# Feed-forward weight chunks of a hybrid encoder block: high and low parts in two pieces, with a signal each, from the fourth chunk on

## The chip, the cores and the metric

The kernel runs as one program on the eight cores of one Trainium2 chip. Each core owns 128 of the 1024 tokens and works without any exchange with the others; all eight read the same feed-forward weights from memory. The metric is the device time in microseconds (us) of the slowest core. TensorE is PE in the profile, VectorE is DVE, ScalarE is ACT, GpSimd is POOL, and SyncE is SP, whose queue issues the transfers that matter here.

## What is computed

The reference is one encoder layer: a norm, one input projection, an RWKV-7 recurrence beside a sliding-window attention, an output projection with a residual, and then the part that the change touches, a dense feed-forward network with a residual, and a last norm.

```python
D_MODEL = 1024
SEQ = 1024
D_FF = -(-8 * D_MODEL // (3 * 256)) * 256        # 2816
...
        x = x + mix @ w_out[l]
        h = rmsnorm(x, norm_ffn_g[l])
        gate, up = jnp.split(h @ w_gate_up[l], 2, axis=-1)
        x = x + (jax.nn.silu(gate) * up) @ w_down[l]
    return rmsnorm(x, norm_final_g)
```

## The kernel before

The program has three stages: input projection and norms, recurrence with attention and the output projection, and the feed-forward network (the functions named `stage3_...`). Every engine has its own list of instructions, written out by hand in the order in which it runs; semaphores tie the lists together. Nothing is scheduled by a planner.

A large product in float32 is made of three matmuls in a faster format. Each operand is split into a high part (the value rounded to that format) and a low part (what the rounding left), and `thrice` adds high x high, high x low and low x high.

The feed-forward weights come in 17 chunks, numbered f = 0 to 16. Chunks 0 to 10 are 256 gate and 256 up columns each (`gate_up`); chunks 11 to 15 are four rows of 128 of the down matrix, all 1024 columns wide (`down`), and chunk 16 is the last two rows. A chunk is 128 x 4096 values (2 MB), the last one half of that. A chunk goes through four engines:

- SP issues its transfer into one of five buffers `f_raw` (`load_chunk`), as soon as PE is done with chunk f - 5.
- ACT copies it to a high part in one of three buffers `f_hi` (`chunk_high`), once it has landed and PE is done with chunk f - 3. The signal is the semaphore `s_fhi`.
- DVE subtracts the high part from the raw values and leaves the low part `f_lo` in the place of the raw values (`chunk_low`). The signal is `s_flo`. Chunk 1 alone has its low part made by POOL, with the semaphore `s_flop`.
- PE waits for the low part (`ready`) and runs 24 matmuls with 512 columns each (12 for the last chunk). For a down chunk it first makes all k rows of the left half of the output (`half` 0), then the same rows for the right half.

Between chunks PE transposes the hidden values of the chunk before (`hidden_across`, tile `hid`), for which DVE and ACT make `hid`, `sil`, `hThi` and `hTlo`, each in its own place between the chunks: in the loop over f, ACT runs `sil` of chunk f, `hThi` of f - 1 and then `chunk_high(f + 3)`; DVE runs `hid` of f, `hTlo` of f - 1 and then `chunk_low(f + 3)`. After the last matmul of each output half come the residual, the norm and the store.

In the listing, `CH` is 4096, `PIECE` is 2048, `NGU` is 11 and `RAW` holds the five places of `f_raw`.

Of the kernel before, what the change touches and what calls it, by code (L numbers as in the profile page):

```python
# [7 lines left out]
ALU = mybir.AluOpType  # L8
ACT = mybir.ActivationFunctionType
AX_X = mybir.AxisListType.X  # L10
F32 = mybir.dt.float32
# [10 lines left out]
KD = D // P  # L22
# [20 lines left out]
NGU = FF // GUC  # L43
# [47 lines left out]
def hybrid_block(nc, x_t, x_own, par_in, w_in, w0, w_up, a_up, g_up, sinks, w_out, w_gu, w_down, norm_final_g,  # L91
# [3 lines left out]
    def sem(name):  # L95
        return root.enter_context(nc.semaphore(name))
# [11 lines left out]
    with root:  # L108
# [119 lines left out]
        PIECE = CH // 2  # L228
        RAW = [(8, 24), (104, 140), (16, 32), (112, 148), (124, 132)]

        def pieces(name, dt=F32):
            return [at(f"{name}{i}", a, [P, 2, (b - a) * 256], dt)[:, :, 0:PIECE] for i, (a, b) in enumerate(RAW)]

        fraw, flo = pieces("f_raw"), pieces("f_lo", F32R)
# [666 lines left out]
        s_fl, s_fhi, s_flo, s_flop = [sem(f"f_landed{i}") for i in range(len(RAW))], sem("f_hi"), sem("f_lo"), sem("f_lo_pool")  # L901
# [4 lines left out]
        def chunk_done(eng, f):  # L906

            if f < NGU:
                B.result(eng, ("gu", f))
            else:  # L910
                eng.wait_ge(s_dn, f - NGU + 1)

        def columns(f):
            return CH if f < NGU else len(DOWN[f - NGU]) * D

        def high_pieces(f):
            return fhi[f % len(fhi)][:, :].rearrange("p (a c) -> p a c", a=2)

        def load_chunk(sp, f):
# [14 lines left out]
            else:  # L934
                first, a = DOWN[f - NGU][0] // 2, len(DOWN[f - NGU]) // 2
                sp.dma_start(fraw[i][:, 0:a, :], w_down[first:first + a].rearrange("a p c -> p a c")).then_inc(s_fl[i], 16)

        def chunk_high(act, f):
            i, n = f % len(RAW), columns(f)
            act.wait_ge(s_fl[i], 16 * (f // len(RAW)) + 16)  # L940
            if f >= len(fhi):
                chunk_done(act, f - len(fhi))
            elif f == 2:
                B.result(act, ("out", 1))
            a = n // PIECE
            act.activation(high_pieces(f)[:, 0:a, :], fraw[i][:, 0:a, :], ACT.Copy).then_inc(s_fhi, 1)  # L946

        def chunk_low(eng, f, signal):

            i, n = f % len(RAW), columns(f)  # L950
            a, c = n // PIECE, slice(0, PIECE)
            eng.wait_ge(s_fhi, f + 1)
            eng.tensor_tensor(flo[i][:, 0:a, c], fraw[i][:, 0:a, c], high_pieces(f)[:, 0:a, c].bitcast(F32), ALU.subtract  # L953
                              ).then_inc(signal, 1)

# [457 lines left out]
        def residual_across(pe, g):  # L1415

            pe.wait_ge(s_x1, g + 1)
            b = B.claim(pe, ("h2", g), g)
            for j in range(4):
                mm = pe.transpose(b[:, j * P:(j + 1) * P], x1[:, (4 * g + j) * P:(4 * g + j + 1) * P], ident)  # L1420
            B.done(mm, ("h2", g))
# [233 lines left out]
        def stage2_vector(dve):  # L1655
# [159 lines left out]
            B.emptied(dve, "ot")  # L1815
            dve.tensor_tensor(mix[:, 0:NP, :], mix[:, 0:NP, :], mixb[:, :, :], ALU.add).then_inc(s_mixed, 1)
            chunk_low(dve, 0, s_flo)

        def stage3_tensor(pe):

            def thrice(o, xhi, xlo, f, c, first, last):
                i = f % len(RAW)
                hi = fhi[f % len(fhi)][:, c]
                lo = flo[i][:, c.start // PIECE, c.start % PIECE:c.start % PIECE + HALF]
                for n, (x, w) in enumerate(((xhi, hi), (xhi, lo), (xlo, hi))):
                    mm = pe.matmul(o, x, w, start=first and n == 0, stop=last and n == 2)  # L1828
                return mm

            def ready(f):
                pe.wait_ge(s_flo, f if f else 1)
                if f:
                    pe.wait_ge(s_flop, 1)

            def gate_up(f):
                ready(f)
                b = B.claim(pe, ("gu", f), 2 + f % 3)
                for k in range(KD):
                    if f == 0:  # L1840
                        if k == 2:
                            residual_across(pe, 1)
                        pe.wait_ge(s_h2lo, k + 1)
                    mm = thrice(b[:, :], h2hi[:, k, :], h2lo[:, k, :], f, slice(k * HALF, (k + 1) * HALF), k == 0, k == KD - 1)
                B.done(mm, ("gu", f))

            def hidden_across(f):
                b = B.claim(pe, ("ht", f), f % 2)
                pe.wait_ge(s_hid, f + 1)
                for j in range(2):  # L1850
                    mm = pe.transpose(b[:, j * P:(j + 1) * P], hid[:, f % 2, j * P:(j + 1) * P], ident)
                B.done(mm, ("ht", f))

            def down(m, half):
                f = NGU + m
                for n, k in enumerate(DOWN[m]):
                    if half == 0:
                        B.emptied(pe, ("ht", k // 2))
                    c = slice(n * D + half * HALF, n * D + half * HALF + HALF)
                    mm = thrice(bank[6 + half][:, :], hThi[:, k, :], hTlo[:, k, :], f, c, k == 0, k == KF - 1)  # L1860
                return mm

            gate_up(0)
            for f in range(1, NGU):
                gate_up(f)
                hidden_across(f - 1)
            for half in range(2):
                B.claim(pe, ("down", half), 6 + half)
            for m in range(len(DOWN)):
                ready(NGU + m)  # L1870
                mm = down(m, 0)
                if m == len(DOWN) - 1:
                    B.done(mm, ("down", 0))
                    B.done(down(m, 1), ("down", 1))
                else:
                    down(m, 1).then_inc(s_dn, 1)
                if m == 0:
                    hidden_across(NGU - 1)
# [10 lines left out]
        def stage3_gpsimd(pool):  # L1889
            def root(n):  # L1890

                pool.tensor_scalar(ms[:, n:n + 1], ms[:, n:n + 1], EPS, None, ALU.add).then_inc(s_rs, 1)

            def power(n):
                pool.tensor_tensor(ms[:, n:n + 1], ms[:, n:n + 1], expo[:, 0:1], ALU.pow).then_inc(s_rs, 1)

            chunk_low(pool, 1, s_flop)
            pool.wait_ge(s_flop, 1)
            pool.wait_ge(s_ss, 1)
            root(0)  # L1900
            pool.wait_ge(s_rs, 1)
            power(0)
            pool.wait_ge(s_rs, 2)
            pool.wait_ge(s_ss, 2)
            root(1)
            pool.wait_ge(s_rs, 3)
            pool.wait_ge(s_ss, 3)
            pool.tensor_tensor(ms[:, 1:2], ms[:, 1:2], ms[:, 2:3], ALU.add).then_inc(s_rs, 1)
            pool.wait_ge(s_rs, 4)
            power(1)  # L1910

        def stage3_scalar(act):
            for f in range(2):
                chunk_high(act, f)
            for g in range(2):
                b = B.result(act, ("h2", g))
                for j in range(4):
                    k = 4 * g + j
                    act.activation(h2hi[:, k, :], b[:, j * P:(j + 1) * P], ACT.Copy, scale=par[:, R_N2 + k:R_N2 + k + 1]
                                   ).then_inc(s_h2, 1)  # L1920
            act.activation(sqs[:, :], x1[:, :], ACT.Square, scale=D ** -0.5, accum_out=ms[:, 0:1]).then_inc(s_ss, 1)
            chunk_high(act, 2)

            def hidden_high(f):
# [3 lines left out]
            for f in range(NGU):  # L1928
                b = B.result(act, ("gu", f))
                if f == 0:  # L1930
                    act.wait_ge(s_rs, 2)
                if f >= 2:
                    act.wait_ge(s_hid, f - 1)
                act.activation(sil[:, f % 2, :], b[:, 0:GUC], ACT.Silu, scale=ms[:, 0:1]).then_inc(s_sil, 1)
                if f:
                    hidden_high(f - 1)
                chunk_high(act, f + 3)
# [12 lines left out]
        def stage3_vector(dve):  # L1950
            dve.wait_ge(s_xo, 16)
            for g in range(2):
# [10 lines left out]
                dve.wait_ge(s_h2lo, 4 * g + 4)  # L1963
                dve.sem_inc(free[g], 1)
            chunk_low(dve, 2, s_flo)

            def hidden_low(f):
# [106 lines left out]
```

## Time and profile before

| what | value |
|---|---|
| median of 2 runs | 447.63 us (446.18 and 449.08) |
| profiled execution, its own time | 448.93 us |
| its span on the slowest core (core 5) | 447.0 us |
| spans of the eight cores | 439.8 to 447.0 us |
| PE busy | 415.6 us, 93% of the span |
| DVE busy | 299.9 us, 67% |
| ACT busy | 223.7 us, 50% |
| POOL busy | 49.4 us, 11% |

Busy time is what the engine spent in instructions; it is an average over stages whose limits differ. The feed-forward stage is the last 105 us of the span, and every question about this change is a question about those. A time of a row is in us from the start of the span.

### The profile page before, as it was taken

What the parts mean: (1) busy time and instruction counts of PE and PEld (TensorE: products, weight loads), DVE (VectorE), ACT (ScalarE), POOL (GpSimd) and SP (SyncE); (2) the same over time, 40 slices, a digit from 0 to 9 for tenths busy, and PEclk for the clock granted to TensorE, in tenths of its full rate; (3) what the DMA queues carried; (4) which work ended last, traced back from release to release, by engine and by line L of the source; (5) the groups of instructions that cost most, each with busy time, mean ns of one, the idle gap of its engine ahead of it and who ended that gap; (6) DMA issues with size and microseconds to landing.
All of it is one profiled execution on the core that took longest, in us unless ns stands there. A gap on an engine that the chain in (4) does not pass through costs nothing.

```text
span 447.0 us, 9526 instructions; the slowest of 8 cores (439.8 to 447.0 us)
## 1 busy us (share of the span) xinstructions
PE 415.6 (93%) x3974; PEld 339.6 (76%) x3974; DVE 299.9 (67%) x472; ACT 223.7 (50%) x359; POOL 49.4 (11%) x38
## 2 busy tenths in 40 slices
PE   0999999999899998999999998899999999999993
PEld 0877867777688887999999887788655788887772
DVE  1895852285979956566778796636046699888762
ACT  3963455576542571323345325241265977776531
POOL 2240000062733000001000000000007100000000
PEclk9999999999999998999999999699999999999998
DMA  8952010101045367636452227399991599999801
GB/s 210 317 188 94 0 48 1 47 1 47 1 100 154 84 148 211 141 127 136 145 121 62 56 61 181 99 246 285 342 328 50 194 301 335 341 336 344 310 4 48
DMA packets 62922, 69.77 MB, mean 156 GB/s; under 512 B 43552, under 2 KB 52896, under 8 KB 58912
## 3 DMA queue, kind: packets, MB, share of 16 engines
q1 hardware_dynamic: 62880, 69.16, 52.0%
q8 instruction: 32, 0.52, 0.6%
q14 instruction: 10, 0.08, 0.1%
HBM read 62.23 MB, written 6.82 MB: 154 GB/s over the span
## 4 chain that ended last, share of the span: by engine, by line
PE 62%; DVE 14%; DMA 10%; ACT 7%; issue 5%; SPq 1%; POOLq 0%; DVEq 0%; POOL 0%; ACTq 0%
PE bank L1828 13%; PE bank L326 13%; PE bank L1156 7%; PE bank L1141 4%; DMA f_raw<-in_w_down 4%; PE bank L993 3%; PE bank L1303 2%; PE bank L1203 2%; PE bank L1209 2%; DMA w_raw<-in_w_in 2%; PE bank L1368 2%; PE bank L336 2%; PE bank L341 2%; ACT f_hi L946 2%; DVE LM L1087 1%
## 5 line engine op out<-in xcount | busy, mean ns | idle before, releaser
L953 DVE TENSOR_TENSOR f_lo<-f_raw,f_hi 128x4096 fp32r<-128x4096 f32 (+1 forms) x16 | 68.5, 4289 | 12.7 <-ACT f_hi L946 12.7
L326 PE MATMUL bank<-hhi,w_hi 128*128 128x512 f32 x144 | 63.6, 442 | 12.0 <-DVE hlo L731 12.0
L946 ACT ACTIVATE f_hi<-f_raw 128x4096 fp32r<-128x4096 f32 (+1 forms) x17 | 59.8, 3529 | 13.6 <-DMA f_raw<-in_w_down 11.6
L326 PE MATMUL bank<-hhi,w_lo 128*128 128x512 f32 x144 | 56.8, 395 | 0.0
L326 PE MATMUL bank<-hlo,w_hi 128*128 128x512 f32 x144 | 56.7, 394 | 0.0
L326 PEld LDWEIGHTS bank<-hhi,w_hi 128*128 128x128 f32 x144 | 27.5, 191 | 19.2 <-DVE hlo L731 12.8
L1828 PE MATMUL bank<-f_hi,h2hi 128*128 128x512 f32 x88 | 35.4, 402 | 0.4 <-DVE h2lo L1961 0.3
L1828 PE MATMUL bank<-f_hi,h2lo 128*128 128x512 f32 x88 | 34.4, 391 | 0.0
L1828 PE MATMUL bank<-f_lo,h2hi 128*128 128x512 f32 x88 | 34.3, 390 | 0.0
L326 PEld LDWEIGHTS bank<-hlo,w_hi 128*128 128x128 f32 x144 | 27.6, 192 | 6.0 <-issue 1.9
L326 PEld LDWEIGHTS bank<-hhi,w_lo 128*128 128x128 f32 x144 | 27.3, 190 | 6.0
L1141 PE MATMUL bank<-x_last,w_own 128*128 128x129 f32 (+2 forms) x176 | 26.7, 295 | 1.8 <-DVE kk L1670 1.8
L1141 PEld LDWEIGHTS bank<-x_last,w_own 128*128 128x128 f32 x176 | 22.8, 192 | 2.7 <-DVE kk L1670 1.9
L1653 DVE COPY_PREDICATED Ts<-cst,bank 128x128 f32<-128x128 uint32 x32 | 9.1, 295 | 21.9 <-PE bank L1156 21.8
L953 POOL TENSOR_TENSOR f_lo<-f_raw,f_hi 128x4096 fp32r<-128x4096 f32 x1 | 9.7, 9688 | 125.1 <-ACT f_hi L946 125.1
L561 POOL TENSOR_TENSOR ab<-kkn,ab 128x512 f32<-128x512 f32 x8 | 13.6, 1695 | 70.1 <-DVE kkn L794 67.5
L1156 PE MATMUL bank<-X,NB 64*64 64x64 f32 x512 | 19.7, 227 | 1.4 <-DMA X<-inv_scratch 1.2
L1546 ACT ACTIVATE XT<-bank 128x256 f32<-128x256 f32 x32 | 12.3, 389 | 17.4 <-PE bank L1156 16.2
L1828 PEld LDWEIGHTS bank<-f_hi,h2hi 128*128 128x128 f32 x88 | 16.5, 188 | 4.6 <-issue 0.9
L1156 PEld LDWEIGHTS bank<-X,NB 64*64 64x64 f32 x512 | 17.6, 139 | 3.1 <-issue 2.3
L1828 PE MATMUL bank<-f_hi,hThi 128*128 128x512 f32 x44 | 17.7, 402 | 1.8 <-DVE f_lo L953 1.8
L1828 PEld LDWEIGHTS bank<-f_hi,h2lo 128*128 128x128 f32 x88 | 16.5, 188 | 3.6
(245 smaller groups left out, 861.1 us busy)
## 6 DMA issues: line engine op xcount, KB each, us to landing
f_raw<-in_w_gu SPq DMA_DIRECT2D x11, 2048.0 KB, 12.5
f_raw<-in_w_down SPq DMA_DIRECT2D x5, 2048.0 KB, 15.9
w_own<-in_w_in SPq DMA_DIRECT2D x11, 512.0 KB, 6.8
w_raw<-in_w_in SPq DMA_DIRECT2D x9, 512.0 KB, 4.4
xin<-in_x_t SPq DMA_DIRECT2D x8, 512.0 KB, 11.8
n_scratch<-NB SPq DMA_DIRECT2D x8, 512.0 KB, 4.3
wo<-in_w_out SPq DMA_DIRECT2D x2, 2048.0 KB, 14.4
X<-inv_scratch SPq DMA_DIRECT2D x16, 128.0 KB, 3.8
```

The costliest lines, as they stand in the source:

```text
L326: mm = pe.matmul(o, w[s][:, k, :], x[:, q, k, :], start=k == 0 and n == 0, stop=k == KD - 1 and n == 2)
L336: B.done(pe.matmul(bank[b][:, :], wad[:, t * P:(t + 1) * P], w_upz[:, :], start=True, stop=True), ("sg", t))
L341: B.done(pe.matmul(bank[b][:, :], a_upz[:, p * P:(p + 1) * P], wad[:, c.start * P:c.stop * P], start=True, stop=True), ("a", n))
L561: pool.tensor_tensor(ab[:, c, p, :], kkn[:, c, p, :], ab[:, c, p, :], ALU.mult).then_inc(s_b, 1)
L946: act.activation(high_pieces(f)[:, 0:a, :], fraw[i][:, 0:a, :], ACT.Copy).then_inc(s_fhi, 1)
L953: eng.tensor_tensor(flo[i][:, 0:a, c], fraw[i][:, 0:a, c], high_pieces(f)[:, 0:a, c].bitcast(F32), ALU.subtract).then_inc(signal, 1)
L993: mm = pe.matmul(bank[b][:, p * P:(p + 1) * P], src[r, t, p, :], other[r, :], start=p == 0, stop=p == NP - 1, skip_group_check=True)
L1141: mm = pe.matmul(bank[7][:, c], own_raw[place(j)][:, k, :], xown[:, k, c], start=k == 0, stop=k == KD - 1)
L1156: mm = pe.matmul(b[r, j * HD:(j + 1) * HD], lhs(4 * g + j, r), rhs(4 * g + j, r), start=j == 0, stop=j == 3, skip_group_check=True)
L1546: B.read(act.activation(dst, b[rows, 0:n], ACT.Copy), job)
L1653: B.read(dve.copy_predicated(halves(m[:, 4 * g:4 * g + 4, :], n, 0), mask, halves(b, n, 0)), ("t", n, g, t))
L1828: mm = pe.matmul(o, x, w, start=first and n == 0, stop=last and n == 2)
```

## The change

From chunk 3 on, `chunk_high` makes the high part in two instructions of 128 x 2048 instead of one of 128 x 4096, each with its own count on `s_fhi`; `chunk_low` does the same for the low part, waits for the matching half of the high part, and counts `s_flo` once for each half. Chunk 16, which is half as large, has one piece. PE waits for the first half ahead of a chunk and for the second half where it first needs it: ahead of the fifth of the eight k blocks of a gate and up chunk, and ahead of the third of the four k rows of a down chunk. Chunks 0 to 2 keep one piece. Transfers, buffers and the arithmetic stay as they are.

```diff
+        WHOLE = 3
...
+        def parts_of(f):
+            a = columns(f) // PIECE
+            return [slice(0, a)] if f < WHOLE else [slice(q, q + 1) for q in range(a)]
+
+        def parts_before(f):
+            return sum(len(parts_of(g)) for g in range(f))
...
         def chunk_high(act, f):
...
-            a = n // PIECE
-            act.activation(high_pieces(f)[:, 0:a, :], fraw[i][:, 0:a, :], ACT.Copy).then_inc(s_fhi, 1)
+            for q in parts_of(f):
+                act.activation(high_pieces(f)[:, q, :], fraw[i][:, q, :], ACT.Copy).then_inc(s_fhi, 1)
 
         def chunk_low(eng, f, signal):
 
             i, n = f % len(RAW), columns(f)
-            a, c = n // PIECE, slice(0, PIECE)
-            eng.wait_ge(s_fhi, f + 1)
-            eng.tensor_tensor(flo[i][:, 0:a, c], fraw[i][:, 0:a, c], high_pieces(f)[:, 0:a, c].bitcast(F32), ALU.subtract
-                              ).then_inc(signal, 1)
+            c = slice(0, PIECE)
+            for j, q in enumerate(parts_of(f)):
+                eng.wait_ge(s_fhi, parts_before(f) + j + 1)
+                eng.tensor_tensor(flo[i][:, q, c], fraw[i][:, q, c], high_pieces(f)[:, q, c].bitcast(F32), ALU.subtract
+                                  ).then_inc(signal, 1)
...
-            def ready(f):
-                pe.wait_ge(s_flo, f if f else 1)
-                if f:
-                    pe.wait_ge(s_flop, 1)
+            def ready(f, q):
+                if q < len(parts_of(f)):
+                    pe.wait_ge(s_flo, parts_before(f) + q if f else 1)
+                    if f:
+                        pe.wait_ge(s_flop, 1)
 
             def gate_up(f):
-                ready(f)
                 b = B.claim(pe, ("gu", f), 2 + f % 3)
                 for k in range(KD):
+                    if k % (KD // 2) == 0:
+                        ready(f, k // (KD // 2))
...
             def down(m, half):
                 f = NGU + m
                 for n, k in enumerate(DOWN[m]):
+                    if half == 0 and n % 2 == 0:
+                        ready(f, n // 2)
...
             for m in range(len(DOWN)):
-                ready(NGU + m)
                 mm = down(m, 0)
```

In the listings below, `f_hi_149`, `_150`, `_151` are the three buffers of the high part, `f_raw_139` to `_143` and `f_lo_144` to `_148` the five buffers of the raw values and of the low part. On ACT, before, the end of its list holds the high parts of chunks 13 to 16:

```order
L946 ACTIVATE f_hi_150<-f_raw_142 128x4096 [waits bank_full3,f_landed3]
L946 ACTIVATE f_hi_151<-f_raw_143 128x4096 [waits ffn_down,f_landed4]
L1926 ACTIVATE hThi<-bank 128x256 [waits bank_full0]
L946 ACTIVATE f_hi_149<-f_raw_139 128x4096 [waits ffn_down,f_landed0]
L946 ACTIVATE f_hi_150<-f_raw_140 128x2048 [waits ffn_down,f_landed1]
```

and the same place of the changed program:

```order
L955 ACTIVATE f_hi_150<-f_raw_142 128x2048 [waits bank_full3,f_landed3]
L955 ACTIVATE f_hi_150<-f_raw_142 128x2048
L955 ACTIVATE f_hi_151<-f_raw_143 128x2048 [waits ffn_down,f_landed4]
L955 ACTIVATE f_hi_151<-f_raw_143 128x2048
L1939 ACTIVATE hThi<-bank 128x256 [waits bank_full0]
L955 ACTIVATE f_hi_149<-f_raw_139 128x2048 [waits ffn_down,f_landed0]
L955 ACTIVATE f_hi_149<-f_raw_139 128x2048
L955 ACTIVATE f_hi_150<-f_raw_140 128x2048 [waits ffn_down,f_landed1]
```

Only the first piece of a chunk waits; the second follows it. DVE's list changes in the same way, with a wait for `s_fhi` ahead of both pieces, and no other instruction changes its place. On PE, before, the start of chunk 13 (left half, first three k rows; the third k row's wait for `bank_free1` is that for the hidden values):

```order
L1828 MATMUL bank<-f_hi_150,hThi 128x512 [waits bank_free0,f_lo_pool,f_lo]
L1828 MATMUL bank<-f_lo_147,hThi 128x512
L1828 MATMUL bank<-f_hi_150,hTlo 128x512
L1828 MATMUL bank<-f_hi_150,hThi 128x512 [waits bank_free0]
...
L1828 MATMUL bank<-f_hi_150,hThi 128x512 [waits bank_free1]
```

and in the changed program:

```order
L1838 MATMUL bank<-f_hi_150,hThi 128x512 [waits bank_free0,f_lo_pool,f_lo]
L1838 MATMUL bank<-f_lo_147,hThi 128x512
L1838 MATMUL bank<-f_hi_150,hTlo 128x512
L1838 MATMUL bank<-f_hi_150,hThi 128x512 [waits bank_free0]
...
L1838 MATMUL bank<-f_hi_150,hThi 128x512 [waits bank_free1,f_lo_pool,f_lo]
```

The wait ahead of the chunk now asks for the first half, and the third k row has a wait of its own for the second half.

## Rows read from the trace of the kernel before

**Rows 1.** The chain that ended last, core 5: start us, us, what.

```profile
395.16 5.47 PE bank L1828 x24
...
400.85 5.48 PE bank L1828 x24
...
406.35 16.99 DMA f_raw<-in_w_down
...
423.37 3.64 ACT f_hi L946
...
427.02 4.44 DVE f_lo L953
...
431.50 7.13 PE bank L1828 x30
```

**Rows 2.** Busy time by stretch, core 5: us, five engines, PEclk, DMA share, GB/s.

```profile
412.30:418.20 5.90, 5.88 (x26) 4.59 (x26) 4.10 (x2) 3.21 (x2) 0.00 (x0) 1.00 1.01 335
```

**Rows 3.** Timeline of PE, core 5: start us, us, instruction, [idle before, releaser].

```profile
346.56 0.39 PE L1828 MATMUL bank<-f_hi,h2hi 128*128 128x512 f32 x1
...
406.53 0.47 PE L1828 MATMUL bank<-f_hi,hThi 128*128 128x512 f32 x1
...
411.87 0.39 PE L1828 MATMUL bank<-f_hi,hTlo 128*128 128x512 f32 x1
412.32 0.41 PE L1851 MATMUL bank<-cst,hid 128*128 128x128 f32 x2
...
417.81 0.39 PE L1828 MATMUL bank<-f_hi,hTlo 128*128 128x512 f32 x1
419.00 0.50 PE L1828 MATMUL bank<-f_hi,hThi 128*128 128x512 f32 x1 [0.80 <-DVE f_lo L953]
419.34 0.40 PE L1828 MATMUL bank<-f_lo,hThi 128*128 128x512 f32 x1
...
424.37 0.39 PE L1828 MATMUL bank<-f_hi,hTlo 128*128 128x512 f32 x1
425.32 0.50 PE L1828 MATMUL bank<-f_hi,hThi 128*128 128x512 f32 x1 [0.56 <-DVE f_lo L953]
...
430.69 0.39 PE L1828 MATMUL bank<-f_hi,hTlo 128*128 128x512 f32 x1
```

**Rows 4.** Instructions on the tile f_hi, core 5: ns min/median/max, first and last start, forms.

```profile
L946 ACT ACTIVATE f_hi<-f_raw x17: 1897/3634/3649, 330.6 to 426.9; 128x4096 fp32r<-128x4096 f32 x16, 128x2048 fp32r<-128x2048 f32 x1
L953 DVE TENSOR_TENSOR f_lo<-f_raw,f_hi x16: 2284/4425/4427, 334.2 to 431.4; 128x4096 fp32r<-128x4096 f32 x15, 128x2048 fp32r<-128x2048 f32 x1
```

**Rows 5.** Timeline of ACT, core 5, chunks 13 to 16.

```profile
410.86 3.63 ACT L946 ACTIVATE f_hi<-f_raw 128x4096 fp32r<-128x4096 f32 x1 [2.97 <-DMA f_raw<-in_w_down]
...
417.19 3.62 ACT L946 ACTIVATE f_hi<-f_raw 128x4096 fp32r<-128x4096 f32 x1 [2.69 <-DMA f_raw<-in_w_down]
...
423.37 5.43 ACT L946 ACTIVATE f_hi<-f_raw 128x4096 fp32r<-128x4096 f32 x2 [2.29 <-DMA f_raw<-in_w_down]
```

**Rows 6.** Timeline of DVE, core 5, low parts of chunks 4, 5, and 15 with 16.

```profile
360.52 4.41 DVE L953 TENSOR_TENSOR f_lo<-f_raw,f_hi 128x4096 fp32r<-128x4096 f32 x1
...
365.88 4.42 DVE L953 TENSOR_TENSOR f_lo<-f_raw,f_hi 128x4096 fp32r<-128x4096 f32 x1
...
427.02 6.63 DVE L953 TENSOR_TENSOR f_lo<-f_raw,f_hi 128x4096 fp32r<-128x4096 f32 x2 [1.42 <-ACT f_hi L946]
```

**Rows 7.** Spans of the two slowest cores, with their mean granted clock.

```profile
core 2: 445.7 us, clock 0.985
...
core 5: 447.0 us, clock 0.986
```

**Rows 8.** Timeline of PE on core 2, ahead of chunk 12 and ahead of chunk 14.

```profile
413.06 0.41 PE L1851 MATMUL bank<-cst,hid 128*128 128x128 f32 x2 [0.33 <-DVEq L1982]
...
424.02 0.39 PE L1828 MATMUL bank<-f_hi,hTlo 128*128 128x512 f32 x1
424.77 0.50 PE L1828 MATMUL bank<-f_hi,hThi 128*128 128x512 f32 x1 [0.37 <-DVE f_lo L953]
```

## The prediction

> **What bounds the kernel now.** I read the chain that ended last first, then the timeline of PE between its pieces, then those of ACT and DVE, and last the same on the second slowest core. On core 5 the chain runs through the matmuls of the gate and up chunks without a gap until 406.3 us, and then leaves PE: a transfer of down weights ends at 423.37, ACT's copy of chunk 15 takes 3.64, DVE's subtraction 4.44, and only then do PE's last 30 matmuls of the left half run, from 431.50 to 438.64 [rows 1]. So PE sees a full chunk 8.13 us after it has landed, and in that time most of PE's work on the chunk before is done too.
>
> The timeline of PE shows what this costs. It stops three times for `f_lo`: ahead of chunks 13, 14 and 15, between the matmul that starts at 417.81 and the one at 419.00, between 424.37 and 425.32, and between 430.69 and 431.50 [rows 1, 3]. A chunk of 24 matmuls takes 5.48 us, 0.228 for each start [rows 1], so the three stops lose 0.96, 0.72 and 0.58. After a stop the next start comes after 0.34 instead of 0.23 (419.00 to 419.34), 0.11 more each time. The chunks themselves arrive every 6.2 to 6.3 us (410.86, 417.19, 423.37, where ACT's idle time ends with the transfer) [rows 5], with the transfer engines fully busy (share 1.01, 335 GB/s) and PE's granted clock at 1.00, the 2.4 GHz level [rows 2].
>
> **The change part by part.** *ACT.* A half takes 1.90 us where the whole takes 3.63, and low halves take 2.28 where the whole takes 4.43; chunk 16 shows both [rows 4]. Two copies in a row overlap: 3.64 and the half of chunk 16 take 5.43 together, so the second half adds 1.79 [rows 1, 5]. A split copy is then 1.90 + 1.79 = 3.69, 0.05 more than before. On DVE 4.43 and a half take 6.63 [rows 6], so a half behind another adds 2.20, and a split subtraction is 2.28 + 2.20 = 4.48, again 0.05 more. The wait that now stands ahead of DVE's second piece holds only that piece and the `hid` and `hTlo` behind it, which stood behind the whole subtraction before.
>
> *From landing to PE.* First half: 1.90 for ACT, 0.02 until DVE starts (427.00 to 427.02 before), 2.28 for DVE, 0.04 until PE starts: 4.24 us after landing, where the whole chunk took 8.13. Second half: DVE's second piece ends 2.20 later, so 6.44. PE needs it after six matmuls, 1.37 us into the chunk.
>
> *Where PE's stops go.* I take the landings as they are, since nothing of the change touches the transfers or the signal that frees `f_raw` for them until PE itself is earlier, and the transfer engines have no free time then. On core 5 a small loss goes first: `hid` is made behind the whole `chunk_low` on DVE, and PE's transposes ahead of chunk 12 wait for it (the step from 411.87 to 412.32 is 0.45 where 0.23 is usual) [rows 3]. With the subtraction done 8.13 - 6.44 = 1.7 us sooner, `hid` is ready in time: 0.22. So chunk 13 can start at 417.81 + 0.23 - 0.22 = 417.82; its first half is there at 410.86 + 4.24 = 415.10 and its second at 417.30. Chunk 14 follows at 417.82 + 5.47 = 423.29; its halves are there at 421.43 and 423.63, and the second is needed at 424.66. Chunk 15 follows at 428.76; its halves are there at 427.61 and 429.81, and the second is needed at 430.13. Chunk 16's high part waits for chunk 13 on PE (423.3) and for ACT (427.1), and DVE makes its low part by about 432.0; PE reaches it at 434.2. Nothing stops PE any more, though the last margin is only 0.3. Chunk 15 moves from 431.50 to 428.76, and the 0.11 of its slow start goes too: 2.85 us on core 5. The tail behind the last matmul (447.0 less 438.64, 8.36 us) is not touched, so core 5 ends at 447.0 - 2.9 = 444.1 [rows 1, 7].
>
> *The other cores.* The metric is the slowest of eight. Core 2 ends at 445.7 [rows 7] and has less to give: PE waits 0.33 ahead of chunk 12 for `hid`, and 0.75 - 0.23 + 0.11 = 0.63 ahead of chunk 14; from there its matmuls run through to the end [rows 8]. That is 0.96, so core 2 ends at 444.7 and is the slowest then. It entered the stage later and is bound by PE itself; no earlier piece helps that. The sum for the metric is 447.0 - 444.7 = 2.3 us. The profiled execution took 448.93 by its own time, 1.9 more than its span; it would take 446.6. It lies 1.3 above the median of the two runs, so against the median I say 447.63 - 2.3 = **445.3 us**.
>
> *The new waits on PE.* There are 13, one in the middle of each of chunks 3 to 15. Nothing is queued behind them but PE's own matmuls; ACT's next copies and SP's next loads wait for those. A wait that is already met costs nothing inside chunk 0, where the first matmul of a k block waits for `h2lo`: 0.39 us, as any other [rows 3]. At the head of a chunk, where the wait asks for three semaphores, a matmul takes 0.47, 0.08 more (at 406.53) [rows 3]. The bounds are 0 and 13 x 0.08 = 1.0 us. I take 0, by the row that is also in the middle of a chunk, and keep 1.0 for the range.
>
> **The rivals.** *The transfers set the end.* The stage loads without a pause, and if each chunk's landing decided when PE may run, chunk 15 would start at 427.61 instead of 431.50, and core 2's chunk 14 would move by the same 3.9 us: 447.63 - 3.9 = 443.7. Against it: with the stops closed, PE has no free time left ahead of chunk 15, so it can't start there. The Trainium skill, Perfetto Trace Analysis, section Identifying the Most-Contended Engine, tells the reader to work on the resource with the highest use, for transfers by bandwidth; with HBM Reference, section Specifications, which gives about 358 GB/s for each core when both of a pair load, the 335 GB/s here would make it the transfers, so the rule speaks for 443.7, while the trace has PE as busy as they are.
>
> *The waits cost what the dearest row says.* Then 1.0 of the 2.3 us is lost on PE, since core 2 is bound there: 446.3. For it: two semaphores are asked for at each new place. Against it: the row in chunk 0.
>
> *Slower: DVE becomes the bound of the gate and up chunks.* DVE starts a low part every 5.36 us there (360.52, 365.88), back to back [rows 6], and PE a chunk every 5.69 (395.16 to 400.85) [rows 1]. The slack is 0.33 for each chunk. If the split costs DVE more, PE loses the excess on each of the chunks 3 to 11, nine of them; the gain of 2.3 is eaten at an excess of 0.26, so at 0.59 for each split. At 1.0 the price is 9 x 0.67 = 6.0, and the time 447.63 - 2.3 + 6.0 = 451.3. Against it: the rows say 0.05. The Trainium skill, Perfetto Trace Analysis, section Optimizing Scalar/DVE Operations, advises larger operations where an engine is saturated, as each pays about 60 ns on DVE and 93 on ScalarE; DVE is nearly saturated here, so this rule speaks against the change, but its 0.06 would leave the slack standing, as the 0.05 of the rows does.
>
> *It doesn't act.* If PE's waits are met no sooner than before, because the halves come too late for some reason that the rows don't show (a late signal, a copy that holds back the other engine), the stops stay and the time is 447.6.
>
> **How the numbers follow.** I give the forecast 0.55, the transfers 0.07, the dear waits 0.20, the slow DVE 0.06 and no action 0.12. The two runs lie 1.45 to either side of their median, so the forecast alone spans 443.9 to 446.7. The range goes down to 442.7, for the transfers' 443.7 with part of that scatter, and up to 448.2, for no action with 0.6 of it. Two per cent, about what a measurement of this kernel can tell from no change, is 9 us; all the stops of PE in this stretch together are far from that. Faster by over 2% gets 0.02, slower 0.02, within 2% 0.96.
>
> **What would show it.** ACT should show two copies of about 1.90 us for each chunk from chunk 3 on, and DVE two of 2.28. The chunks should land as often as before. PE should run from the gate and up chunks to the last down matmul with no stop for `f_lo` of more than a tenth of a us, and the chain should stay on PE there, with no transfer in it. A matmul in the middle of a chunk should still start 0.23 after the one before. The slowest core should be one that entered the stage late. The forecast is wrong if PE still stops ahead of chunk 15 (the margin of 0.3), if a step of 0.3 appears at every new wait, or if the landings themselves move.

## The result and the profile after

| what | before | after |
|---|---|---|
| median of all runs | 448.89 us (42 runs) | 445.48 us (43 runs, 442.93 to 495.82) |
| ratio after to before | | 0.9941, 95% interval 0.9925 to 0.9957 |
| profiled execution, its own time | 448.93 us | 445.32 us |
| span of the slowest core | 447.0 us (core 5) | 443.5 us (core 7) |

The changed kernel is faster by 0.59% (0.43 to 0.75), which is 2.6 us of 447.63 (1.9 to 3.4) and well inside the two per cent of the prediction. In some executions the cores of one die show a lower granted clock and the time is longer; the ratios here leave those out, the medians don't.

The slowest core is now core 7. The chain that ended last on it answers to [rows 1] (start us, us, what):

```profile
400.64 5.47 PE bank L1838 x24
...
406.34 5.47 PE bank L1838 x24
411.81 0.22 PE bank L1863 x2
412.03 23.16 PE bank L1838 x102
...
435.29 0.70 DVE x L2006
```

The transfer, the copy and the subtraction have left the chain. From the transposes ahead of chunk 12 the last 102 matmuls run as one piece, 0.227 us for each start, up to the residual `x` that ends the stage. The timeline of PE on core 7 shows the three places where core 5 stopped for `f_lo` [rows 3], and the step into the transposes ahead of chunk 12:

```profile
411.42 0.39 PE L1838 MATMUL bank<-f_hi,hTlo 128*128 128x512 f32 x1
411.65 0.38 PE L1863 MATMUL bank<-cst,hid 128*128 128x128 f32 x2
411.79 0.48 PE L1838 MATMUL bank<-f_hi,hThi 128*128 128x512 f32 x1
...
417.11 0.39 PE L1838 MATMUL bank<-f_hi,hTlo 128*128 128x512 f32 x1
417.34 0.39 PE L1838 MATMUL bank<-f_hi,hThi 128*128 128x512 f32 x1
...
422.55 0.39 PE L1838 MATMUL bank<-f_hi,hTlo 128*128 128x512 f32 x1
422.78 0.39 PE L1838 MATMUL bank<-f_hi,hThi 128*128 128x512 f32 x1
...
427.99 0.39 PE L1838 MATMUL bank<-f_hi,hTlo 128*128 128x512 f32 x1
428.22 0.39 PE L1838 MATMUL bank<-f_hi,hThi 128*128 128x512 f32 x1
...
429.35 0.39 PE L1838 MATMUL bank<-f_hi,hTlo 128*128 128x512 f32 x1
429.58 0.39 PE L1838 MATMUL bank<-f_hi,hThi 128*128 128x512 f32 x1
```

Chunks 13, 14 and 15 start at 417.34, 422.78 and 428.22, each 0.23 after the matmul before and 5.44 after the chunk before. The last pair is the middle of chunk 15 (428.22 and six matmuls of 0.227 give 429.58), where the new wait stands: again a step of 0.23 and a duration of 0.39.

ACT on core 7, chunks 13 to 16, answers to [rows 5], and the tile's groups (ns min/median/max, first and last start, forms) to [rows 4]:

```profile
409.83 3.72 ACT L955 ACTIVATE f_hi<-f_raw 128x2048 fp32r<-128x2048 f32 x2 [1.76 <-DMA f_raw<-in_w_down]
...
416.47 3.73 ACT L955 ACTIVATE f_hi<-f_raw 128x2048 fp32r<-128x2048 f32 x2 [2.91 <-DMA f_raw<-in_w_down]
...
421.44 5.53 ACT L955 ACTIVATE f_hi<-f_raw 128x2048 fp32r<-128x2048 f32 x3 [0.98 <-DMA f_raw<-in_w_down]
```

```profile
L955 ACT ACTIVATE f_hi<-f_raw x30: 1897/1917/3645, 330.4 to 425.1; 128x2048 fp32r<-128x2048 f32 x27, 128x4096 fp32r<-128x4096 f32 x3
...
L963 DVE TENSOR_TENSOR f_lo<-f_raw,f_hi x29: 2280/2283/4427, 334.1 to 427.8; 128x2048 fp32r<-128x2048 f32 x27, 128x4096 fp32r<-128x4096 f32 x2
```

DVE on core 7 answers to [rows 6]; the rows are the first `hid` of the stage, the low parts of chunks 4, 14 and of 15 with 16, and the residual:

```profile
354.00 0.48 DVE L1992 SCALAR_TENSOR_TENSOR hid<-bank,small,sil 128x256 f32<-128x256 f32 x1
...
360.08 4.48 DVE L963 TENSOR_TENSOR f_lo<-f_raw,f_hi 128x2048 fp32r<-128x2048 f32 x2
...
418.42 4.49 DVE L963 TENSOR_TENSOR f_lo<-f_raw,f_hi 128x2048 fp32r<-128x2048 f32 x2 [2.14 <-ACT f_hi L955]
...
423.39 6.70 DVE L963 TENSOR_TENSOR f_lo<-f_raw,f_hi 128x2048 fp32r<-128x2048 f32 x3
435.29 0.69 DVE L2006 TENSOR_TENSOR x<-bank,x 128x512 f32<-128x512 f32 x1 [5.20 <-PE bank L1838]
```

Chunk 14 landed at 416.47; its first half is complete at 418.42 + 2.28 = 420.70, its second at 418.42 + 4.49 = 422.91: 4.23 and 6.44 us after landing. A split copy takes 3.72 or 3.73, a split subtraction 4.48 or 4.49.

The first and the last of the rows on DVE give a measure that doesn't depend on when a core entered the stage: **the stage time**, from DVE's first `hid` to its first residual `x`. Core 5 before:

```profile
354.17 0.48 DVE L1979 SCALAR_TENSOR_TENSOR hid<-bank,small,sil 128x256 f32<-128x256 f32 x1
...
438.73 0.69 DVE L1993 TENSOR_TENSOR x<-bank,x 128x512 f32<-128x512 f32 x1 [5.08 <-PE bank L1828]
```

That is 84.56; core 7 after takes 81.29. Over the eight cores it was 82.56 (core 2) to 84.91 (core 0) before and is 81.29 to 81.34 after. The whole scatter is gone: every core runs the stage at PE's pace, with one stop of 0.6 ahead of the first transposes that all have in common, and the last to enter (core 7, at 354.00) is the last to end.

The landings did not move. On core 5 before, DVE makes the last `h2lo`, which is ahead of its first `hid`, at 345.35, and chunk 15 lands at 423.37 [rows 5], 78.02 later:

```profile
345.35 1.12 DVE L1961 SCALAR_TENSOR_TENSOR h2lo<-bank,par,h2hi 128x128 fp32r<-128x128 f32 x4 [2.06 <-ACT h2hi L1919]
```

The same core after:

```profile
342.64 1.12 DVE L1974 SCALAR_TENSOR_TENSOR h2lo<-bank,par,h2hi 128x128 fp32r<-128x128 f32 x4 [2.06 <-ACT h2hi L1932]
...
420.37 5.53 ACT L955 ACTIVATE f_hi<-f_raw 128x2048 fp32r<-128x2048 f32 x3 [2.62 <-DMA f_raw<-in_w_down]
```

That is 77.73, with a stage time of 81.33 instead of 84.56. Over the eight cores the mean of this time is 77.3 before and 76.9 after, 76.7 in `before_again` and 76.0 in `again`, while the stage time falls by 1.2 to 3.6.

### The profile page after: what moved, and what is told of

The parts are those of the page before. It is cut to its first block, busy times and chain, and to the rows that moved or that the text cites. A ratio compares the mean times of both kernels' runs of the same rounds, so it can differ in the third digit from the quotient of the medians.

```text
span 443.5 us, 9565 instructions; the slowest of 8 cores (436.7 to 443.5 us)
## 1 busy us (share of the span) xinstructions
PE 413.6 (93%) x3974; PEld 339.4 (77%) x3974; DVE 300.5 (68%) x485; ACT 224.7 (51%) x372; POOL 49.4 (11%) x38
## 4 chain that ended last, share of the span: by engine, by line
PE 74%; DVE 7%; DMA 7%; ACT 6%; issue 3%; SPq 1%; POOLq 0%; DVEq 0%; POOL 0%; ACTq 0%
PE bank L1838 18%; PE bank L326 15%; PE bank L1166 8%; PE bank L1151 5%; PE bank L1003 4%; DMA n_scratch<-NB 3%; PE bank L1313 2%; PE bank L1213 2%; PE bank L1219 2%; DMA w_raw<-in_w_in 2%; PE bank L336 2%; PE bank L341 2%; PE bank L1378 2%; PE bank L1356 2%; PE bank L1206 2%
## 5 line engine op out<-in xcount | busy, mean ns | idle before, releaser
L963 DVE TENSOR_TENSOR f_lo<-f_raw,f_hi 128x2048 fp32r<-128x2048 f32 (+1 forms) x29 | 69.4, 2433 | 8.6 <-ACT f_hi L955 8.3
L955 ACT ACTIVATE f_hi<-f_raw 128x2048 fp32r<-128x2048 f32 (+1 forms) x30 | 61.0, 2083 | 12.8 <-DMA f_raw<-in_w_down 9.2
L1166 PE MATMUL bank<-XT,Ts 64*64 64x64 f32 x512 | 19.3, 227 | 0.4 <-DVE Ts L1663 0.4
L1166 PE MATMUL bank<-X,NB 64*64 64x64 f32 x512 | 18.7, 221 | 1.0 <-DMA X<-inv_scratch 1.0
L1166 PEld LDWEIGHTS bank<-XT,Ts 64*64 64x64 f32 x512 | 17.1, 140 | 2.6 <-issue 0.9
```

Of the source, the lines that this page charges most:

```text
L955: act.activation(high_pieces(f)[:, q, :], fraw[i][:, q, :], ACT.Copy).then_inc(s_fhi, 1)
L963: eng.tensor_tensor(flo[i][:, q, c], fraw[i][:, q, c], high_pieces(f)[:, q, c].bitcast(F32), ALU.subtract).then_inc(signal, 1)
L1166: mm = pe.matmul(b[r, j * HD:(j + 1) * HD], lhs(4 * g + j, r), rhs(4 * g + j, r), start=j == 0, stop=j == 3, skip_group_check=True)
```

## The experiments

The intervals of the ratios are 0.3 to 1.6% wide, as much as the effects, so the readings below rest on the stage times, of one profiled execution each; the ratio stands beside them. For kernels that move the first `hid` itself, the time runs from the last row of `h2lo` on DVE (four instructions, from the first) to `x` (before 91.38 to 93.73, after 90.11 to 90.16).

| run | stage time over its cores, us | ratio to before (95%) |
|---|---|---|
| `again` | 81.29 to 81.33 | 0.9981 (0.9929 to 1.0034) |
| `before_again` | 82.23 to 84.90 | 0.9992 (0.9937 to 1.0047) |
| `down_only` | 81.30 to 81.33, one 81.84 | 0.9983 (0.9953 to 1.0012) |
| `gate_up_only` | 82.40 to 84.17 | 1.0002 (0.9987 to 1.0017) |
| `both_at_head` | 81.28 to 81.66 | 0.9931 (0.9898 to 0.9963) |
| `high_only` | 81.79 to 83.52 | 0.9995 (0.9969 to 1.0020) |
| `low_only` | 81.32 to 82.68 | 0.9952 (0.9894 to 1.0009) |
| `low_in_32` | 95.32 to 95.38, four 100.73 to 100.76 | 1.0266 (1.0186 to 1.0346) |
| `two_products` | 77.07 to 79.61 | 0.9859 (0.9810 to 0.9909) |
| `third_too`, from `h2lo` | 89.28 to 89.72 | 0.9962 (0.9928 to 0.9997) |
| `third_too_2`, from `h2lo` | 89.27 to 90.88 | 0.9933 (0.9875 to 0.9991) |
| `third_four`, from `h2lo` | 89.28 to 89.31, one 89.69 | 0.9935 (0.9872 to 0.9999) |

**`again` and `before_again`: the two kernels unedited, once more.**

> The changed kernel once more, as the yardstick of this group. Ratio to the kernel before 0.994, as measured. On every core the time from DVE's first hid to its first residual x is 81.3 us (82.6 to 84.9 before).

> The kernel before once more, with a profile, so that the stage times of this group have one of before beside them. Ratio 1.000, and 82 to 85 us from DVE's first hid to its first residual x, spread over the cores by when their chunks land.

The stage times repeat: at PE's pace on all cores with the change, scattered over 2.7 us without it. By the ratio `again` missed its 0.994, and its interval holds both that and 1. The waits of PE on core 6 of the kernel before (waiting line, releaser: us in total, times, longest) show a second kind of stop:

```profile
PE bank L1851 <- DVEq L1982: 1.9, 4, 0.6
PE bank L1828 <- DVE f_lo L953: 0.8, 2, 0.6
```

One of the four stops for `hid` (0.6) is ahead of the first transposes in the kernel before and in the changed one; the other three, 1.3 us together, are of the kind that the prediction counted on core 5 as 0.22. On core 6 they outweigh those for `f_lo`. The trace of the kernel before has them too: PE on core 0, with the longest stage time (84.91), ahead of chunk 11.

```profile
404.83 0.41 PE L1851 MATMUL bank<-cst,hid 128*128 128x128 f32 x2 [0.79 <-DVEq L1982]
```

**`down_only` and `gate_up_only`: which chunks matter.** The first keeps chunks 0 to 10 whole, the second the down chunks.

```diff
-        WHOLE = 3
+        WHOLE = NGU
```

```diff
-            return [slice(0, a)] if f < WHOLE else [slice(q, q + 1) for q in range(a)]
+            return [slice(0, a)] if f < WHOLE or f >= NGU else [slice(q, q + 1) for q in range(a)]
```

> Only the down chunks (11 to 16) are made in pieces. Theory (the gain is PE's stops for f_lo and for hid in the down chunks): nearly the same as the changed kernel, ratio 0.994, 81.3 to 81.5 us from hid to x. Rival (a part of the gain comes from the gate and up chunks, where low parts and hid come sooner): 0.996 to 0.998, 82 us or more.

> Only chunks 3 to 10 are made in pieces; the down chunks are whole. Theory: no gain, ratio 0.999 to 1.001, the three stops for f_lo stay, and 82.5 to 84.9 us from hid to x as before. Rival: 0.996 to 0.998, 82 us or so.

By the stage times the gain is in the down chunks. Pieces in the gate and up chunks alone leave the scatter of before; pieces in the down chunks alone bring 81.30 to 81.33 on seven cores. By the ratio `down_only` shows no clear gain (0.9983, up to 1.0012), no more than `again` beside it. On core 2 the timeline of PE has one stop:

```profile
395.05 0.41 PE L1863 MATMUL bank<-cst,hid 128*128 128x128 f32 x2 [0.30 <-DVEq L1995]
```

Chunk 10 landed late there (386.37), and `hid` of chunk 8 stood on DVE behind its whole low part. So the pieces of the gate and up chunks guard a margin, and brought nothing on the seven cores where the chunk was in time.

**`both_at_head`: the halves on ACT and DVE, but PE waits for both ahead of the chunk.**

```diff
-                if q < len(parts_of(f)):
-                    pe.wait_ge(s_flo, parts_before(f) + q if f else 1)
+                if q == 0:
+                    pe.wait_ge(s_flo, parts_before(f + 1) - 1 if f else 1)
```

> High and low parts in two pieces from chunk 3 on, but PE waits for both halves ahead of a chunk. Theory (two things shorten the way from landing to PE: 1.7 us by ACT and DVE working on one chunk at once, 2.2 more by PE starting on the first half): 6.44 us from landing to PE instead of 4.24; PE stops again for less than a us in all ahead of chunks 14 and 15 on the cores where they land late, 81.3 to 82.5 us from hid to x, against 81.3 and 82.6 to 84.9. Rival (PE's start on the first half is what closes the stops): 82.5 to 84 us.

Four cores stay at 81.3, four lose 0.15 to 0.35. On core 1 the timeline of PE shows it ahead of chunk 15:

```profile
421.38 0.39 PE L1838 MATMUL bank<-f_hi,hTlo 128*128 128x512 f32 x1
421.81 0.50 PE L1838 MATMUL bank<-f_hi,hThi 128*128 128x512 f32 x1
```

A step of 0.43 and the slow start behind it, 0.3 in all. In this execution the start on the first half is worth at most 0.35 us, and nothing on half of the cores; the overlap, which brings the whole chunk at 6.44 instead of 8.13, does nearly all. But chunk 15 landed here no later than 76.8 us after `h2lo`. In the changed kernel's own profile, where core 5 had it after 77.73, the early start did more. DVE's low part of chunks 15 and 16 and PE's start of chunk 15 there:

```profile
422.32 6.70 DVE L963 TENSOR_TENSOR f_lo<-f_raw,f_hi 128x2048 fp32r<-128x2048 f32 x3 [1.78 <-ACT f_hi L955]
```

```profile
425.73 0.39 PE L1838 MATMUL bank<-f_hi,hThi 128*128 128x512 f32 x1
```

The second half is complete at 422.32 + 4.49 = 426.81, so PE began 1.1 us ahead of it; by an estimate from these rows a wait for the whole would have cost that. On six of the eight cores PE began chunk 15 ahead of its second half, by 0.2 to 1.1 us. The overlap serves every chunk; the early start covers the ones that land latest.

**`high_only` and `low_only`: one engine's split at a time.** In the first DVE makes the low part in one instruction behind both high pieces, and PE waits for all of it ahead of the chunk; in the second ACT makes the high part in one, and DVE's two pieces wait for it, with PE starting on the first.

```diff
-            for j, q in enumerate(parts_of(f)):
-                eng.wait_ge(s_fhi, parts_before(f) + j + 1)
-                eng.tensor_tensor(flo[i][:, q, c], ...
+            a = n // PIECE
+            eng.wait_ge(s_fhi, parts_before(f + 1))
+            eng.tensor_tensor(flo[i][:, 0:a, c], ...
```

```diff
-            for q in parts_of(f):
-                act.activation(high_pieces(f)[:, q, :], fraw[i][:, q, :], ACT.Copy).then_inc(s_fhi, 1)
+            a = n // PIECE
+            act.activation(high_pieces(f)[:, 0:a, :], fraw[i][:, 0:a, :], ACT.Copy).then_inc(s_fhi, 1)
```

> ACT makes the high part in two pieces, but DVE makes the low part in one, behind both. Theory: no gain, 3.69 + 4.43 and the hand-overs, 8.2 us from landing to PE; 82.5 to 85 us from hid to x, ratio 0.999 to 1.001. Rival (ACT's pieces alone help, as sil and hThi get in earlier): 82 us or less.

> ACT makes the high part of a chunk in one piece, DVE the low part in two with a signal each, and PE starts on the first half. 3.64 + 2.28 and the hand-overs, 6.0 us from landing to PE for the first half and 8.2 for the second, which PE needs 1.4 us into the chunk, so as if the chunk were there after 6.8. Theory (each us off the way from landing to PE counts until the stops are closed; 8.1 leaves stops, 6.4 nearly none): 81.3 to 82.3 us from hid to x, between the kernel before and the changed one. Rival (only ACT and DVE at work on one chunk at once closes the stops): 82.3 us or more.

With ACT's split alone PE's waits on core 4 still have stops for `f_lo`:

```profile
PE bank L1838 <- DVE f_lo L963: 1.3, 2, 1.0
PE bank L1863 <- DVEq L1995: 0.6, 1, 0.6
```

Its stage times, 81.79 to 83.52, have a mean of 82.7, against 83.8 and 83.3 in the two profiles of the kernel before. With ratio 0.9995 no gain is shown, though the interval (down to 0.9969) leaves room for 1.4 us. With DVE's split alone, the stops for `f_lo` are gone on core 5, and those for `hid` remain:

```profile
PE bank L1863 <- DVEq L1995: 1.5, 2, 0.9
```

Without the 0.6 ahead of the first transposes that is 0.9 in one stop. By the durations, DVE there ends the first half 3.65 + 2.28 = 5.9 us after landing and the second at 3.65 + 4.50 = 8.2, as late as the whole before, and `hid` and `hTlo` stand behind it. So an early signal for the first half closes nearly all of one kind of stop, and the end at 6.44 closes both.

**`low_in_32`: DVE's low parts of chunks 3 to 10 in 32 instructions of 128 x 128 instead of two.** It prices the prediction's slower rival.

```diff
+            few = 1 if f < WHOLE or f >= NGU else 16
...
+                for r in range(few):
+                    c = slice(r * PIECE // few, (r + 1) * PIECE // few)
+                    ins = eng.tensor_tensor(flo[i][:, q, c], ...
+                ins.then_inc(signal, 1)
```

> As the changed kernel, but DVE makes the low parts of chunks 3 to 10 in 32 instructions each, 16 for each half, the last of a half with the signal. It tells what an instruction more costs on DVE and from where DVE is the bound. By the rows, 0.05 us for each extra instruction: 30 extra, 1.5 us, so DVE starts a chunk every 6.9 us against PE's 5.7; less a head start of 3.5 us, PE loses some 6 us over eight chunks: 87 us from hid to x, ratio to the kernel before 1.008. If extra instructions are free while they queue: 81.3 us. If each costs 0.2: over 100 us.

The timeline of DVE on core 1:

```profile
351.06 6.56 DVE L966 TENSOR_TENSOR f_lo<-f_raw,f_hi 128x128 fp32r<-128x128 f32 x32
...
358.57 6.55 DVE L966 TENSOR_TENSOR f_lo<-f_raw,f_hi 128x128 fp32r<-128x128 f32 x32
```

and the waits of PE there:

```profile
PE bank L1866 <- DVEq L1998: 13.1, 9, 1.6
```

Thirty more instructions cost 6.55 - 4.48 = 2.07 us, 0.069 each. The Trainium skill, Perfetto Trace Analysis, section Optimizing Scalar/DVE Operations, gives about 60 ns; the trace agrees nearly. DVE now needs 7.51 a chunk where PE needs 5.69. Eight chunks at 1.82 are 14.6, and the stage is 14.0 longer on four cores. My expectation of some 6 us fell by two terms. It priced an instruction at 0.05, so a chunk at 6.9 and not 7.51, which is 4.9 over eight chunks; and it gave DVE a head start of 3.5 us to spend first. There is none, as PE's transposes wait for `hid` (nine stops, 13.1 us), and `hid` stands behind the low part of a later chunk on the same engine. On cores 2 to 5 the stage took 5.4 more: PE stopped for 1.6 us ahead of one chunk after another, as on the other four, and between 370 and 400 us its granted clock fell from 1.00, the 2.4 GHz level, to 0.81 and stayed there until the end of the stage. Why it fell on these cores alone isn't shown.

**`two_products`: in the down chunks the product low x high (hidden x weights) is left out**, so that PE has 16 matmuls for a chunk. It takes PE out of the way to see what stands behind it.

```diff
+                terms = ((xhi, hi), (xhi, lo), (xlo, hi)) if f < NGU else ((xhi, hi), (xhi, lo))
...
```

> As the changed kernel, but the down chunks leave out the product of the low part of the hidden values with the high part of the weights: 16 matmuls a chunk instead of 24. It tells how far off the transfers are as the next bound. Theory (PE alone bounds the stage now, the transfers stand next): 3 to 4 us less, 77.5 to 78.5 us from hid to x instead of 81.3, where PE's own share alone would give 81.3 - 44 x 0.228 = 71.3; PE stops ahead of every chunk from 13 on. Rival (the transfers bound the stage already): 81 us.

The stage time shrinks by 1.7 to 4.2 us, where 44 matmuls were taken away, 42 of them ahead of the first `x`: 9.5 us at 0.227. PE's waits on core 5, with 79.61 the least gain:

```profile
PE bank L1839 <- DVE f_lo L963: 4.7, 5, 1.2
PE bank L1864 <- DVEq L1996: 1.8, 2, 1.1
```

With a third of the down chunks' matmuls gone PE waits for `f_lo` again, ahead of the chunks and at the new waits in the middle of them. The next bound, the arrival of the chunks with what follows it, lies 1.7 to 4.2 us behind PE, different from core to core. On core 6, after stops of 1.89 and 0.99, PE's granted clock was 0.54 from 416.5 to 420.0, near the 1.2 GHz level, with a start every 0.43 us; core 4 shows the same for 3 us. What that cost the two cores isn't shown.

**`third_too`, `third_too_2` and `third_four`: further in the same direction.** The first two (the same kernel twice) split chunk 2 as well; the third also makes four pieces of each down chunk, with a wait ahead of each k row.

```diff
-        WHOLE = 3
+        WHOLE = 2
```

```diff
+            w = PIECE if f < NGU else PIECE // 2
+            return [(slice(q, q + 1), slice(r, r + w)) for q in range(a) for r in range(0, PIECE, w)]
...
-                    if half == 0 and n % 2 == 0:
-                        ready(f, n // 2)
+                    if half == 0:
+                        ready(f, n)
```

> Pieces from the third chunk on (chunk 2 too). Theory (PE alone sets the stage now, so any stop of PE that is taken away shows in full): DVE can start the low part of chunk 2 some 1.7 us sooner, hid of chunk 0 stands behind it, and PE's stop of 0.6 us ahead of its first transposes goes with its slow restart; ratio to the kernel before 0.992, 0.7 us below the changed kernel. Rival (the transfers set the end now): no difference from the changed kernel, 0.994.

> Pieces from the third chunk on, once more with more time. From DVE's last h2lo to x 89.3 us, against 90.1 for the changed kernel, on most cores, and up to 0.4 more where the last chunks land late; ratio to the kernel before 0.992.

> Pieces from the third chunk on, and four pieces instead of two in each down chunk (three quarters of the waits are new). Theory (with the stop ahead of the transposes gone, the transfers come within reach on some cores; quarters bring the first piece to PE about 2 us sooner, at 0.05 to 0.07 us of DVE time for each extra instruction): 89.3 us from h2lo to x on all eight cores. Rival (the extra instructions or waits cost more than they bring): 89.5 us or more on most cores. Ratio 0.992 by the first.

With chunk 2 split, `hid` of chunk 0 is ready in time and the stop of 0.6 ahead of the first transposes is gone: 89.3 instead of 90.1 where nothing else stops PE. But PE, 0.8 earlier, now meets the chunks. On core 3 of `third_too` the timeline of PE stops in the middle of chunk 15, at the new wait; below it stands DVE's low part of chunks 15 and 16:

```profile
422.03 0.39 PE L1838 MATMUL bank<-f_hi,hTlo 128*128 128x512 f32 x1
422.56 0.50 PE L1838 MATMUL bank<-f_hi,hThi 128*128 128x512 f32 x1
```

```profile
418.01 6.70 DVE L963 TENSOR_TENSOR f_lo<-f_raw,f_hi 128x2048 fp32r<-128x2048 f32 x3 [2.08 <-ACT f_hi L955]
```

The second half is there at 418.01 + 4.49 = 422.50, and that is what PE waited for. In `third_too_2` four cores stay at 89.27 to 89.34 and the worst loses 1.6 (90.88), most of it in a stop for `hid`: chunk 11 landed late on core 1, and `hid` of chunk 9 stood behind both halves of its low part.

```profile
402.73 0.41 PE L1863 MATMUL bank<-cst,hid 128*128 128x128 f32 x2 [1.02 <-DVEq L1995]
```

With four pieces seven cores are at 89.28 to 89.31 and one at 89.69; six cores of `third_too` and four of `third_too_2` do as well, so that four pieces help isn't shown by this one profile. What all three have is the 0.8 us of the first stop, on the cores where nothing else stops PE. By the ratio none of them is told from the changed kernel (0.9933 to 0.9962 against 0.9941).

## Why the prediction was right, and where it missed

The forecast was 445.3 us, a gain of 2.3; the ratio gives 2.6. The mechanism held: PE's stops for `f_lo` and `hid` in the down chunks close, and the landings stay. Terms of the sum were sized wrongly, those for `hid` above all. That the total came within 0.3 us is in part luck: 2.3 is worked out from two cores of one execution, and the stage times of that execution fall by 1.2 (core 2) to 3.6 us (core 0) when all go to 81.3.

- *Durations.* The split copy was to take 3.69 and takes 3.73; the split subtraction 4.48, as measured. PE was to have the halves 4.24 and 6.44 after landing, with 0.04 of that for its own start; DVE is done with them at 4.23 and 6.44.
- *PE's stops close.* Shown: no stop for `f_lo` on core 7, and one piece of 102 matmuls; 81.3 on all eight cores, and again on all eight in `again`. The landings were taken as they are, and they stayed (77.73 and 78.02 on core 5).
- *The start on the first half* was needed where the prediction had it. On core 5, by its times, chunk 15 would start 1.05 ahead of its second half (428.76 and 429.81), with a margin of 0.3 at the new wait. After, it started 1.1 ahead, and the margin is 427.09 - 426.81 = 0.28. But the prediction doesn't say how much each part of the change brings: the start on the first half is worth 0 to 0.35 us in `both_at_head`, and about 1.1 on this core by the estimate above; the rest comes from the chunk being complete sooner.
- *The stops for `hid`* were under-counted: 0.22 on core 5, 0.33 on core 2. They are 1.3 on core 6 of `before_again`, 0.9 on core 5 of `low_only`. The prediction read the two slowest cores only, whose stops for `f_lo` were larger; core 0 of the same trace had one for `hid` of 0.79.
- *The size.* Core 2 was to lose 0.96, so 82.56 would become 81.60, and core 5 2.85, so 84.56 would become 81.71. All cores run at 81.3. Core 2 loses 0.3 more than the sum: ahead of chunk 12 the sum took only the idle time of 0.33 [rows 8] where the step from 412.34 to 413.06 is 0.72, 0.49 too long, and the other steps of the stage, each longer by less than 0.03 than on core 7 after, make some 0.1. On core 5 the sum left out the transposes ahead of chunk 11, where no stop is printed: 406.21 to 406.53 is 0.32, and 411.65 to 411.79 on core 7 after is 0.14. The rest there, some 0.2, is again in steps that are each longer by less than 0.03. The rows of PE before that [rows 3] and [rows 8] go on from, on core 2 and on core 5:

```profile
412.34 0.39 PE L1828 MATMUL bank<-f_hi,hTlo 128*128 128x512 f32 x1
```

```profile
406.21 0.41 PE L1851 MATMUL bank<-cst,hid 128*128 128x128 f32 x2
```

- *The slowest core is one that entered late.* Shown: the last to enter is the last to end. It fits that the ratio gives 2.6 and not the 3.3 by which core 5's stage time of 84.56 is above 81.3: before, core 5 was the slowest though core 2 entered later (354.90), and that core had less to lose. In both profiles the last to enter has the lowest mean granted clock of the eight (0.985 before, 0.988 after); that the one makes the other isn't shown.
- *The new waits cost nothing.* Shown at the new wait in chunk 15: a step of 0.23. The dear waits (446.3) fall, and the row that priced them was misread: the 0.47 at 406.53 follows transposes, as the 0.48 at 411.79 on core 7 after does, while the heads of chunks 13 to 15 there, with the same three semaphores, take 0.39.
- *The transfers set the end* (443.7). As the forecast had it, PE has no free time to use earlier chunks. The distance of 3.9 was read from one chunk on one core; `two_products` gives 1.7 to 4.2, and in `third_too` PE on core 3, given 0.8, loses 0.4 of it again (89.72 against 89.28). The rule of the Trainium skill, Perfetto Trace Analysis, section Identifying the Most-Contended Engine, to work on the resource with the highest use, which the prediction cited for this rival, did not decide here: the engines for transfers were fully busy before [rows 2], and the gain came from the steps between landing and PE, with the transfers' code as it was.
- *Slower by DVE.* The excess was forecast at 0.05 for each split, and DVE's cadence in the gate and up chunks is 5.43 (360.08 to 365.51, the start of chunk 5's low part) instead of 5.36, still under PE's 5.69. The rival's formula, chunks times excess, is near what `low_in_32` measured: 14.6 for the eight chunks that were cut there, and 14.0 in the stage.

## What to carry over

When a chain of copy, convert and multiply feeds a busy engine, cut the pieces so that the two engines ahead work side by side; here that served every chunk, while the consumer's early start on the first piece was worth nothing for most chunks and up to 1.1 us, by estimate, for the latest one. Look for the small instruction that stands behind the long one in the same list: here `hid`, 0.48 us long, held PE on some cores more than the weights did. When the scatter of a stage over the cores is gone, the engine that paces it is reached; what is left is less work on it, an earlier entry, or a stop that all cores have in common, as the 0.6 ahead of the first transposes.

## What was not expected of the hardware

A wait in the middle of PE's matmuls that asks for two semaphores already met costs nothing that the trace can show (step 0.23, duration 0.39). Instructions added on DVE cost 0.05 to 0.07 us each, in one cut as in thirty. PE's granted clock fell to 0.81 on four cores of `low_in_32` and not on the other four, which stopped as often and as long ahead of the first chunks. And eight cores that enter the stage within 7 us of each other (347.20 to 354.00) take 81.29 to 81.34 us for it, 0.05 apart, once no transfer is waited for.
